# The decay sums of a prefix slab as two fp32 products of 18 columns, in place of five of six

### Which function is being tuned?

```python
def step(h, inp):                       # one chunk of the sequence
    xc, dtc, bc, cc = inp
    cum = jnp.cumsum(dtc * a, axis=1)
    ...
    last = cum[:, -1]
    w_s = jnp.exp(last[:, None] - cum) * dtc
    h_new = h * jnp.exp(last)[..., None, None] + jnp.einsum('bsgr,bsgrp,bsgn->bgrpn', w_s, xc, bc)
    return h_new, y
```

### What does the change do?

`dta` gets a fourth slot. Slot 2 is cleared at the start, slots 0 and 1 hold the two tiles' dt\*a as before, and slot 3 receives their sum, by one more VectorE instruction in `gates` for each prefix slab. The products then take three adjacent slots at once: `after` times slots 0 to 2, and `ones` times slots 1 to 3 added to it. Column by column this gives after\*d0 + ones\*d1, after\*d1 + ones\*0, and after\*0 + ones\*(d0+d1). The own slab keeps its way.

```diff
-    dtv, dta = sb("dtv", [P, 3, SH]), sb("dta", [P, 3, SH])
+    dtv, dta = sb("dtv", [P, 3, SH]), sb("dta", [P, 4, SH])
...
             out = bank(SUM)
-            for at, parts in ((0, ((after, 0), (ones, 1))), (6, ((after, 1),)), (12, ((ones, 0), (ones, 1)))):
-                for m, (lhs, j) in enumerate(parts):
-                    mm = pe.matmul(out[:, 384 + at:390 + at], lhs, dta[:, j, :], start=(m == 0), stop=(m == len(parts) - 1))
-            mm.then_inc(sums_done, 1)
+            pe.matmul(out[:, 384:402], after, dta[:, 0:3, :].rearrange("p j h -> p (j h)"), start=True, stop=False)
+            pe.matmul(out[:, 384:402], ones, dta[:, 1:4, :].rearrange("p j h -> p (j h)"), start=False, stop=True).then_inc(sums_done, 1)
...
             ch.wait()
-            v.tensor_tensor(dta[:, 0:m, :], l[:, :, 6:12], rep(a_neg), ALU.mult).then_inc(gates_done, 1)
+            if s < OWN:
+                ch.step(v.tensor_tensor(dta[:, 0:2, :], l[:, :, 6:12], rep(a_neg), ALU.mult))
+                v.tensor_tensor(dta[:, 3, :], dta[:, 0, :], dta[:, 1, :], ALU.add).then_inc(gates_done, 1)
+            else:
+                v.tensor_tensor(dta[:, 0:m, :], l[:, :, 6:12], rep(a_neg), ALU.mult).then_inc(gates_done, 1)
...
         ch.done(v.memset(zero[:, :], 0.0))
+        ch.done(v.memset(dta[:, 2, :], 0.0))
```

### What does the profiler show before the change?

One profiled execution on the slowest core, in us unless ns is written; L12 is line 12 of the kernel. 1 busy time (PEld: TensorE's weight loads), 2 busy tenths in 40 slices (PEclk: granted clock), 3 DMA queues, 4 the chain that ended last, 5 costly groups with the idle time before them and its releaser, 6 DMA issues.

```text
span 800.7 us, 12804 instructions; the slowest of 8 cores (784.0 to 800.7 us)
## 1 busy us (share of the span) xinstructions
PE 722.6 (90%) x5230; PEld 699.9 (87%) x5230; DVE 498.0 (62%) x919; ACT 290.0 (36%) x475; POOL 103.2 (13%) x105
## 2 busy tenths in 40 slices
PE   1889999999999999999777898979699999999992
PEld 1889999999999999989677787859599999999992
DVE  5678566666767752675765876685655555554335
ACT  2244141514333333243443444533533333332210
POOL 0000000000000000101543444460000000000003
PEclk9989999999999999999697898869788898889997
DMA  8841222222313014257976764833236444544401
GB/s 230 225 147 60 82 94 89 67 87 76 126 43 130 20 60 122 82 151 177 200 45 138 162 136 110 234 142 115 97 129 239 159 159 163 183 180 159 158 1 54
DMA packets 59289, 100.70 MB, mean 126 GB/s; under 512 B 9616, under 2 KB 46680, under 8 KB 53344
## 3 DMA queue, kind: packets, MB, share of 16 engines
q1 hardware_dynamic: 57280, 92.82, 40.1%
q10 hardware_dynamic: 1952, 7.08, 2.8%
HBM read 80.74 MB, written 17.18 MB: 122 GB/s over the span
## 4 chain that ended last, share of the span: by engine, by line
PE 77%; DVE 8%; SPq 4%; DMA 4%; issue 3%; ACT 3%; POOL 1%; DVEq 0%; POOLq 0%; ACTq 0%
PE psum L793 21%; PE psum L795 20%; PE psum L794 20%; DMA kB<-c_lo_rows 2%; PE psum L874 2%; PE psum L788 2%; SPq L518 1%; POOL p_lo L757 1%; PE psum L939 1%; SPq L586 1%; PE psum L940 1%; PE psum L961 1%; PE psum L963 1%; PE psum L838 1%; PE psum L857 1%
## 5 line engine op out<-in xcount | busy, mean ns | idle before, releaser
L1868 DVE TENSOR_TENSOR s_lo<-s_raw,s_hi 128x2048 fp32r<-128x2048 f32 x37 | 86.7, 2343 | 85.4 <-ACT s_hi L1406 85.2
L1406 ACT ACTIVATE s_hi<-s_raw 128x2048 fp32r<-128x2048 f32 x35 | 67.0, 1915 | 123.4 <-PE psum L795 123.4
L793 PE MATMUL psum<-h_hi,s_hi 128*128 128x264 f32 x352 | 105.4, 299 | 2.3 <-DVE h_lo L1947 2.3
L794 PE MATMUL psum<-h_lo,s_hi 128*128 128x264 f32 x352 | 105.4, 299 | 0.0
L795 PE MATMUL psum<-h_hi,s_lo 128*128 128x264 f32 x352 | 105.2, 299 | 0.0
L793 PE MATMUL psum<-hT_hi,wx_hi 128*128 128x256 f32 (+1 forms) x320 | 94.4, 295 | 5.3 <-DVE hT_lo L1517 2.7
L795 PE MATMUL psum<-hT_hi,wx_lo 128*128 128x256 f32 (+1 forms) x320 | 92.6, 289 | 0.0
L794 PE MATMUL psum<-hT_lo,wx_hi 128*128 128x256 f32 (+1 forms) x320 | 92.6, 289 | 0.0
L757 POOL TENSOR_TENSOR p_lo<-p_raw,p_hi 128x512 fp32r<-128x512 f32 (+2 forms) x54 | 72.5, 1350 | 64.9 <-ACT p_hi L1348 64.7
L793 PEld LDWEIGHTS psum<-h_hi,s_hi 128*128 128x128 f32 x352 | 73.4, 208 | 2.3 <-issue 2.3
L793 PE MATMUL psum<-hT_hi,wk_hi 128*128 128x256 f32 (+2 forms) x248 | 74.1, 299 | 0.9 <-DVE wk_lo L1512 0.9
(11 more groups left out here) (276 smaller groups left out, 1775.7 us busy)
## 6 DMA issues: line engine op xcount, KB each, us to landing
s_raw<-in_w_stream SPq DMA_DIRECT2D x37, 1024.0 KB, 5.8
v<-v_rows SPq DMA_DIRECT2D x6, 1152.0 KB, 11.7
xb<-in_x_win ACTq DMA_DIRECT2D x13, 512.0 KB, 3.9
v_rows<-v_stage SPq DMA_DIRECT2D x16, 384.0 KB, 2.3
w_raw<-in_w_ch SPq DMA_DIRECT2D x10, 512.0 KB, 4.1
kB<-k_hi_ch SPq DMA_DIRECT2D x6, 592.0 KB
kA<-k_hi_ch SPq DMA_DIRECT2D x6, 592.0 KB, 6.6
kA<-k_lo_ch SPq DMA_DIRECT2D x6, 592.0 KB, 8.8
```

Source lines behind the costliest of these rows:

```text
L793: pe.matmul(out, lhs[0], rhs[0], start=first, stop=False)
L794: pe.matmul(out, lhs[0], rhs[1], start=False, stop=False)
L1406: a.activation(s_hi[u % HR][:, :, :], s_raw[u % RR][:, :, :], ACT.Copy).then_inc(s_hi_done, 1)
L1868: v.tensor_tensor(s_lo[u % HR][:, :, :], s_raw[u % RR][:, :, :], raw_view(s_hi[u % HR][:, :, :]), ALU.subtract).then_inc(s_lo_done, 1)
```

### How fast was the old version?

| | |
|---|---|
| time, median of 3 (lowest to highest) | 797.39 us (792.49 to 798.15) |
| span of the profiled execution, slowest core (core 1) | 800.7 us |
| spans of the 8 cores | 784.0 to 800.7 us |
| TensorE matmul busy | 722.6 us, 90% |
| VectorE / ScalarE / GpSimd busy | 498.0 / 290.0 / 103.2 us |
| decay sums (L849), records on TensorE | 70 matmuls, 70 weight loads, 73.7 to 301.8 us, in seven slabs |
| mean granted TensorE clock, cores 0 to 3 / 4 to 7 (medians) | 0.924 / 0.941 |
| share of TensorE in the chain that ended last | 77% |

### Faster or slower?

The edit saved 0.74% of the run time.

The median after is 791.02 us against 796.95 us before, each of 20 executions. The ratio is 0.9926, with a 95% interval of 0.9909 to 0.9944, so the kernel became 0.74% faster, 5.9 us (4.5 to 7.3 us). In some executions, and on one chip in all but one, one group of four cores was granted a lower clock throughout, so comparisons leave these executions out, and on that chip they go by the median of the other four, cores 4 to 7.

A forecast was written before the change was run, and what follows sets the result against it. The prediction took TensorE to bound the kernel in the prefix, where the change acts. Its terms summed as 797.4 - 4.4 + 0.5 = 793.5 us, with a range of 789 to 798 us.

The forecast's parts named there:

- What bounds the kernel there: Prefix, 60 to 330 us: TensorE's only listed waits come to 2.0 us, so what its list loses, the prefix gains.
- The price of a pass: Sums of each prefix slab: 0.104 us per weight load, ten records become four, saving 0.62 us a slab, 4.4 us for seven.
- Columns are free: Prefix sums: 18 columns instead of six cost no more than a load, as transposes take 128 columns at 0.12 us each.
- The added VectorE instruction: Each prefix slab: about 0.17 us plus a wait, estimated 0.3 us, vanishing in 5.6 us of slack before the operands' use.
- The clock: the step that missed: Attention and the stage after it: the throttle may take back a little of what a denser prefix saves, counted as 0.5 us.
- The fall of the granted clock by 0.02: Later stages, 468 us: 0.02 less mean clock costs about 11 us, giving 804 us; no chance of its own stated.

### Why was the prediction right, and which term was too small?

**The main cause, shown.** TensorE works through the prefix with almost no waits, and each fp32 product of a few columns costs it two passes of 0.112 us. The change took six of ten passes from each of seven slabs. Ten took 1.03 us and four 0.36 us; from the first block of sums to the transposes behind the seventh the prefix became 4.76 us shorter on TensorE (228.20 to 223.44 us). With the ten passes put back alone, and everything else of the change kept, the gain was gone: ratio to the kernel before 0.9994 (0.9962 to 1.0026), with the prefix again at its old length, 227.2 us from the first block to the seventh where the change has 223.1 us. With ten passes of 18 columns for each slab it was 1.0006 (0.9975 to 1.0036). Measured was a gain of 5.9 us (4.5 to 7.3 us); the 4.76 us lie within it.

**What bounds the kernel there.** The prediction read from the few waits of TensorE (2.0 us between 60 and 330 us) that what its list loses, the prefix gains. That held: the waits are the same two afterwards, and all eight cores gained the same. That the gain reaches the end one for one was tested with a dose: 280 more passes of 128 columns, 31.3 us by their distance, cost 30.3 us at the end (medians of four cores).

**The price of a pass: the term that was too small.** The prediction divided the 1.04 us of a block of ten weight loads by ten, 0.104 us for each, and so expected 4.4 us from seven slabs. But the first matmul of a block is followed by the second after only 0.03 us, and from there on they are 0.112 us apart (in the kernel after, the first pair takes 0.14 us and the second 0.23 us): 1.03 us is about 0.03 + 9 x 0.112, and 0.36 us about 0.03 + 3 x 0.112. Removing six removes six full distances, 0.67 us, and seven slabs 4.7 us. Forty passes in a row took 4.47 us, 0.112 us each. "TensorE: Matmul & The Clock Gate" of the Trainium skill, section "LDWEIGHTS (loading the stationary operand)", gives the time of a weight load as the number of its columns divided by 1.2, in ns, from which 107 ns is an estimate for 128. The traces here show 112 ns from pass to pass, and that is the number to use. That the load is what a pass takes is the likely reading, as neither 6 nor 18 nor 128 moving columns change the distance, but no run varied the weight columns.

**Columns are free.** The prediction held that 18 columns cost no more than six, since the transposes take 128 at 0.12 us. Its 0.12 us was the stretch that five overlapping loads cover, 0.61 us, divided by five; from the first load of the transposes to the next instruction's it is 0.58 us, and the result is the same. Shown: ten passes of 18 columns took 1.04 us from load to load, as ten of six had, and forty of 128 took 4.47 us.

**The added VectorE instruction.** It was said to vanish in 5.6 us of slack. It takes 0.17 us, ends over 5 us ahead of its use, and with it alone the prefix kept its length.

**The clock: the step that missed.** The prediction took 0.5 us off the gain, because the throttle would take back a part in the later stages. Nothing of this is seen: the measured gain is larger than the passes by 1.1 us, not smaller, though its interval is wide beside a term of 0.5 us. Together, this term and the price of a pass make 0.8 us of the 2.0 us between the forecast gain of 3.9 us and the measured 5.9 us. The fall of the granted clock by 0.02, the rival that would have given 804 us, didn't come either: when both kernels ran on another chip, its cores 4 to 7 were granted a mean clock of 0.943 before and 0.944 after.

**How much the range proves.** The forecast of 793.5 us lay 2.5 us above the measured 791.0 us, 0.4 us of it because the kernel before came out at 797.0 us over 20 executions in place of 797.4 us over three. The range of 789 to 798 us was wide enough to hold the old time as well, so that the time fell into it says little; that the mechanism was right is shown by the prefix and by the run with the passes put back.

**What stays open.** The 1.1 us between the 4.76 us of the prefix and the 5.9 us. The comparison on cores 4 to 7 of the other chip gave 5.8 us. It may be chance, as the prefix's gain lies in the interval of 4.5 to 7.3 us; it may be a stage after the prefix. The traces can't place it: attention, from the last product of the values to the first of the output, took 152 to 158 us from core to core in the profiled execution before and 152 to 164 us in that after, and hides 1 us. The 8.3 us by which the slowest cores of the two profiled executions differ are 4.8 us of the prefix, 5.6 us lost in attention and 9.1 us won behind it, of which 8.2 us stand in the gate and up products, 138.1 against 129.9 us at a granted clock of 0.87 and 0.98. These two swings are of the size of the scatter from core to core and from execution to execution, so they aren't put down to the change.

### What carries over to other kernels?

Count small products by passes, not by columns or flops: an fp32 product with 128 weight columns cost 2 x 0.112 us here whether it had 6, 18 or 128 columns, so products that share their stationary operand should stream all their columns at once, if need be with a padded or precomputed operand that an engine with slack prepares. Take the price of one from the steady distance of records, not from a block divided by its number. And where a stage lies before others with a clock that moves, read the gain in that stage, where it repeats to 0.1 us, as two profiled executions can differ by more than the change at their end.

### What did the runs show of the hardware?

- In a row of 50 passes of six columns TensorE's clock fell to half while the engine was busy without a gap: 0.68 granted over about its first 7 us, 0.50 in the next 4 us, and the last ten passes took 2.13 us in place of 1.03 us, so the distance of passes doubled with the clock. The same row with 40 of its passes at 128 columns kept 1.00. Twenty such products in each slab cost 57 us with six columns and 30.3 us with 128.
- With the ten passes of the kernel before, in each slab, the clock stayed at 1.00 through the prefix, as it did with four, so the change gained nothing by it.
- The prefix took the same time to 0.1 us on all eight cores and in all executions profiled (227.2 us with ten passes, 223.1 us with four), while attention alone varied by 12 us from core to core of one execution (152 to 164 us).
